# Modulation rows in four column tiles, and the second chunk's long-convolution taps moved out of the last gated-projection pairs

### What does this kernel compute?

```python
def adaln_params(cond, w, b):                  # cond (N, D), w (D, 6 D)
    mod = (jax.nn.silu(cond) @ w + b)[:, None, :]
    return jnp.split(mod, 6, axis=-1)

def conformer_conv(h, w_in, b_in, dw_w, dw_b, ln_g, ln_b, w_out, b_out):
    a, gt = jnp.split(h @ w_in + b_in, 2, axis=-1)
    z = a * jax.nn.sigmoid(gt)
    z = depthwise_conv(z, dw_w, dw_b)          # 31 taps
    z = jax.nn.silu(layer_norm(z, ln_g, ln_b))
    return z @ w_out + b_out

def conv_ffn(h, w_up, conv_w, conv_b, w_down):
    z = depthwise_conv(h @ w_up, conv_w, conv_b)   # 3 taps
    gate, val = jnp.split(z, 2, axis=-1)
    return (jax.nn.silu(gate) * val) @ w_down
```

### What does the change do?

The condition vectors are held as 32 columns per row tile, of which 2 are filled and 30 are zero. The eight products of a group go to four tiles of 32 array columns (row tile k to column tile k mod 4), each of which accumulates two of them in its own 32 partitions of PSUM. ScalarE copies all 128 partitions, and the turning product contracts over 128 partitions with a constant that adds the four partial rows. Apart from this, CONV_B hands out 0, 0, 0 in place of 9, 10, 14 steps in the last three pairs of chunk B's glu, and the up pairs of the first three feed-forward groups of chunk A take 9 steps in place of 7. The cm stage keeps its steps.

```diff
--- before.py
+++ after.py
@@ -44,7 +44,7 @@
 CB = ZC + CTX - PAD
 LAG = 5
 CONV_A = (20, 16, 21, 16, 14, 21, 21, 17)
-CONV_B = (22, 22, 22, 22, 23, 9, 10, 14)
+CONV_B = (22, 22, 22, 22, 23, 0, 0, 0)
 
 
 VEC = {}
@@ -54,7 +54,7 @@
     at = 0
     for name, n in (("ada_b0", 48), ("ada_b1", 48), ("norm_g", 64), ("cmb_in", 16), ("dw_w", 8 * CW), ("dw_b", 8),
                     ("ln_g", 8), ("ln_b", 8), ("b_out", 8), ("cond", 16), ("sink", 16),
-                    ("cw0", 4 * 2 * FT), ("cw1", 4 * 2 * FT)):
+                    ("cw0", 4 * 2 * FT), ("cw1", 4 * 2 * FT), ("pick", 2)):
         VEC[name] = (at, n)
         at += n
     return at
@@ -206,8 +206,9 @@
         u_both = sb("u_both", [P, 2, GA], F32, rU)
         cgv = sb("cgv", [P, 2, GA], F32, rU + 8 * GA)
         ug, uv, cg, cv = u_both[:, 0], u_both[:, 1], cgv[:, 0], cgv[:, 1]
-        ada_row = sb("ada_row", [2, 2, 2 * P], F32, rU + 8 * GA)
-        assert rU + 8 * GA + 16 * P <= rT
+        ada_row = sb("ada_row", [P, 2, 2 * P], F32, rU + 8 * GA)
+        silu_c = sb("silu_c", [P, KT, 32], F32, rU + 8 * GA + 16 * P)
+        assert rU + 8 * GA + 16 * P + KT * 128 <= rT
         T = sb("T", [P, KT, GA], F32, rT)
         ada_slot = [sb(f"ada_slot{j}", [P, KT, 2 * P], F32, rS + 8192 * j) for j in range(2)]
         assert rT + KT * GB * 4 <= rS and rT + (KT - 1) * GA * 4 + MIX * 4 <= rS + 704
@@ -252,7 +253,6 @@
         vec_sb = sb("vec_sb", [P, NV], F32, take(NV * 4))
         cst = sb("cst", [P, 3, P], F32, take(3 * P * 4))
         bcst = sb("bcst", [P, 3, P], BF16, take(3 * P * 2))
-        silu_c = sb("silu_c", [P, KT, 2], F32, take(64))
         mod = [sb(f"mod{l}", [P, 2, 48], F32, take(384)) for l in range(2)]
         u_edge = sb("u_edge", [P, 2 * FT], F32, take(8 * FT))
         eps_t = sb("eps_t", [P, 1], F32, take(4))
@@ -434,6 +434,7 @@
 
         @block.gpsimd
         def _(pool):
+            nc.gpsimd.memset(silu_c[:], 0.0)
             nc.gpsimd.memset(eps_t[:], EPS).then_inc(eps_set, 1)
             pool.wait_ge(ada_used, ADA_FIRST)
             nc.gpsimd.memset(zA[:, :, 0:PAD], 0.0)
@@ -477,7 +478,7 @@
                 act.wait_ge(ada_used, g + 1)
                 if above_zero(g - 1):
                     act.wait_ge(ada_turned, g - 1)
-                A(ada_row[:, g % 2], PS[0:2, 6 + g % 2, 0:2 * P], ACT.Copy).then_inc(row_ready, 1)
+                A(ada_row[:, g % 2], PS[:, 6 + g % 2, 0:2 * P], ACT.Copy).then_inc(row_ready, 1)
 
             def squares(x, src, t):
                 if above_zero(x["s"]):
@@ -583,7 +584,7 @@
             act.wait_ge(const_loaded, 48)
             act.wait_ge(eps_set, 1)
             cond = vec_sb[:, VEC["cond"][0]:VEC["cond"][0] + 16].rearrange("p (k a) -> p k a", a=2)
-            A(silu_c[:], cond, ACT.Silu).then_inc(cond_ready, 1)
+            A(silu_c[:, :, 0:2], cond, ACT.Silu).then_inc(cond_ready, 1)
             for x in ph:
                 if "hosted" in x:
                     continue
@@ -1376,7 +1377,7 @@
                             if not first_of(i):
                                 zl(p - 1, i - 1)
                             if ln and gi < end:
-                                conv(3)
+                                conv(4)
                             if ln and gi == end:
                                 ln_early(ln, i)
                             dve.wait_ge(evacuated, 2 * q + 1)
@@ -1385,7 +1386,7 @@
                             conv3(ug, cg, gate_conv, gate_mid, p, f0 + i)
                             split(q + 1, 0)
                             if ln and gi < end:
-                                conv(4)
+                                conv(5)
                             if ln and gi == end:
                                 ln_late(ln, i)
                             if narrow and gi == 0:
@@ -1625,14 +1626,17 @@
                 if above_zero(g - 1):
                     pe.wait_ge(row_ready, g - 1)
                 for k in range(KT):
-                    last = MM(PS[0:2, 6 + g % 2, 0:2 * P], silu_c[:, k, :], weights[:, k, :], start=(k == 0), stop=(k == KT - 1))
+                    c0 = 32 * (k % 4)
+                    last = MM(PS[c0:c0 + 32, 6 + g % 2, 0:2 * P], silu_c[:, k, :], weights[:, k, :], start=(k < 4), stop=(k >= 4),
+                              tile_position=(0, c0))
                 last.then_inc(ada_used, 1)
 
             def ada_turn(g):
 
                 pe.wait_ge(row_ready, g + 1)
                 for r in range(2):
-                    last = MM(ada_sums(2 * g + r, 1), ada_row[:, g % 2, r * P:(r + 1) * P], ident[0:2, 0:2], start=True, stop=True)
+                    last = MM(ada_sums(2 * g + r, 1), ada_row[:, g % 2, r * P:(r + 1) * P], vec_sb[:, ds(VEC["pick"][0], 2)],
+                              start=True, stop=True)
                 last.then_inc(ada_turned, 1)
 
             def ada_group(g):
@@ -1933,7 +1937,8 @@
     dw = x["cm_dw_w"][0].reshape(CW, KT, P).transpose(2, 1, 0).reshape(P, KT * CW)
     vec = np.concatenate([cols(x["ada_b"][0]), cols(x["ada_b"][1]), cols(x["norm_g"]), cols(x["cm_b_in"][0]), dw,
                           cols(x["cm_dw_b"][0]), cols(x["cm_ln_g"][0]), cols(x["cm_ln_b"][0]), cols(x["cm_b_out"][0]), cond,
-                          np.broadcast_to(x["attn_sink"][0][None, :], (P, NQ)), conv_cols(0), conv_cols(1)], axis=1)
+                          np.broadcast_to(x["attn_sink"][0][None, :], (P, NQ)), conv_cols(0), conv_cols(1),
+                          np.tile(np.eye(32, 2, dtype=np.float32), (4, 1))], axis=1)
     xT = np.concatenate([x["x"][0], x["ctx"][0]]).T.reshape(KT, P, TOK).transpose(1, 0, 2)
     consts, masks, rope = shape_constants()
     arrays = {"xT": xT, "wstream": wstream, "adastream": adastream, "vec": vec, "consts": consts,
```

### Where does the old version spend its time?

How to read it: one execution, slowest core, us unless ns; L and a number is a source line. 1 busy time by engine, 2 the same in 40 slices (tenths; PEclk the granted TensorE clock), 3 DMA queues, 4 the chain that set the end, 5 groups by cost and what they waited for, 6 DMA issues and landing times. The chain is left out here.

```text
span 3142.5 us, 45091 instructions
## 1 busy us (share of the span) xinstructions
PE 2916.3 (93%) x17388; PEld 2530.8 (81%) x17388; DVE 2088.4 (66%) x2979; ACT 1284.3 (41%) x1888; POOL 124.9 (4%) x176
## 2 busy tenths in 40 slices
PE   7999989999999989999987589989899999999997
PEld 3777767899999989999975467767689899878785
DVE  3789988889876566655745546556467566684665
ACT  3222133533436353333432536656545334443332
POOL 0000000000000000000000003222100000000000
PEclk9999999999999999999998789989999999999998
DMA  6333332223222212223221120000032333333332
GB/s 245 126 135 137 135 130 88 74 88 94 74 88 68 74 61 87 81 87 94 74 82 59 41 67 1 1 1 1 16 92 81 94 88 100 94 92 120 96 95 85
DMA packets 66520, 263.14 MB, mean 84 GB/s; under 512 B 6960, under 2 KB 7216, under 8 KB 60080
## 3 DMA queue, kind: packets, MB, share of 16 engines
q1 hardware_dynamic: 58368, 213.17, 21.8%
q0 software_dynamic: 5760, 41.95, 3.7%
q10 hardware_dynamic: 2224, 5.69, 0.5%
HBM read 256.58 MB, written 4.19 MB: 83 GB/s over the span
## 5 line engine op out<-in xcount | busy, mean ns | idle before, releaser
L1600 PE MATMUL PS<-a_hi,w_hi 128*128 128x322 f32 (+7 forms) x3584 | 914.5, 324 | 81.6 <-DVE a_lo L1031 45.3
L1600 PE MATMUL PS<-a_lo,w_hi 128*128 128x322 f32 (+7 forms) x3584 | 898.7, 319 | 0.0
L1600 PE MATMUL PS<-a_hi,w_lo 128*128 128x322 f32 (+7 forms) x3584 | 898.3, 319 | 0.0
L1600 PEld LDWEIGHTS PS<-a_hi,w_hi 128*128 128x128 f32 x3584 | 610.7, 191 | 136.3 <-issue 56.6
L1600 PEld LDWEIGHTS PS<-a_lo,w_hi 128*128 128x128 f32 x3584 | 613.0, 191 | 25.3 <-issue 2.1
L1600 PEld LDWEIGHTS PS<-a_hi,w_lo 128*128 128x128 f32 x3584 | 611.1, 191 | 25.2
L956 DVE TENSOR_TENSOR w_lo<-raw,w_hi 128x1024 fp32r<-128x1024 f32 (+2 forms) x380 | 443.2, 1171 | 227.4 <-ACT w_hi L473 220.6
L473 ACT ACTIVATE w_hi<-raw 128x1024 fp32r<-128x1024 f32 (+2 forms) x380 | 385.8, 1016 | 1.6 <-DVE zB L1468 1.4
L1600 PE MATMUL PS<-z_hi,w_hi 128*128 128x320 f32 (+1 forms) x1056 | 300.8, 339 | 30.0 <-DVE z_lo L1345 27.9
L1600 PE MATMUL PS<-z_hi,w_lo 128*128 128x320 f32 (+1 forms) x1056 | 298.6, 337 | 0.0
L1600 PE MATMUL PS<-z_lo,w_hi 128*128 128x320 f32 (+1 forms) x1056 | 298.4, 337 | 0.0
(11 more groups left out here) (243 smaller groups left out, 3332.0 us busy)
## 6 DMA issues: line engine op xcount, KB each, us to landing
raw<-wstream SPq DMA_DIRECT2D x380, 512.0 KB, 3.6
ada_slot<-adastream POOLq DMA_DIRECT2D x40, 1024.0 KB, 5.3
ada_first<-adastream SPq DMA_DIRECT2D x4, 2048.0 KB, 20.3
h<-xT SPq DMA_DIRECT2D x1, 2640.0 KB, 15.3
h<-xT ACTq DMA_DIRECT2D x1, 2480.0 KB, 11.6
out<-h ACTq DMA_DIRECT2D x1, 2048.0 KB, 9.3
out<-h SPq DMA_DIRECT2D x4, 512.0 KB, 2.8
rope_sb<-rope ACTq DMA_DIRECT2D x1, 1024.0 KB, 5.1
```

The lines of the kernel that those rows point to most:

```text
L1600: last = MM(PS[:, 2 * j + m, 0:n], wt[:, j, k, :], mv[:, k, m * n:(m + 1) * n], start=(k == 0 and p_ == 0), stop=(k == tiles - 1 and p_ == 2))
```

### How fast was the old version?

| | before |
|---|---|
| median of 3 runs | 3151.08 us (3143.76 to 3152.97) |
| the profiled execution, its own time | 3144.25 us |
| its span in the trace | 3142.5 us |
| mean granted TensorE clock | 0.968 of full speed |
| PE busy | 2916.3 us (93%) |
| VectorE (DVE) busy | 2088.4 us (66%) |
| ScalarE (ACT) busy | 1284.3 us (41%) |
| modulation-row products (L1628, out of ada_slot) | 151.9 us in 640 records, 392 ns mean |

### Did it help?

Change in run time: -1.4%.

| | before | after |
|---|---|---|
| median | 3150.63 us (3143.76 to 3152.97, 4 runs) | 3104.65 us (3103.41 to 3104.71, 4 runs) |
| profiled execution: own time, span | 3144.25, 3142.5 us | 3104.6, 3102.8 us |
| mean granted TensorE clock | 0.968 | 0.955 |
| PE busy, DVE busy | 2916.3, 2088.4 us | 2812.3, 2085.7 us |

The change made the kernel faster by 46 us; the ratio is 0.9857 (95% interval 0.984 to 0.9874). The two profiled executions differ by 39.7 us only: the executions of the kernel before lie in two groups, near 3143 us and at 3150 to 3154 us, and its profile is one of the first group.

The account below looks back on a forecast made before the run. TensorE was taken to bound the two gated projections, with VectorE close behind. The terms summed as 16 + 5 + 9 + 4 + 3 - 3 = 34 us, so 3151 - 34 = 3117 us, range 3096 to 3142.

Parts of the forecast that it names:

- Length of a group: Modulation-row group of 3.62 us: about 2.0 us removed, as each fp32 product's second record waits for the same tile.
- the lower bound of a quarter: Modulation-row group: 0.9 us if all four column tiles overlap; the other bound was 3.62 us, no overlap.
- The group behind a pair: Gated projections: this row group covers the gate product and VectorE's split for the next pair; only 1.2 us can go.
- The group between a pair's units: Gated projections, the row group inside a pair: gives 1.6 us of TensorE's 2.8 us per pair.
- a cap from VectorE's idle time: Gated projections: VectorE's idle time caps the gain at about 2 us per pair in the first, 1 us in the second.
- The rows behind the cap: Profile windows of the two gated projections: VectorE idle 12.9 and 5.35 us in 100.
- the first five pairs: Chunk B's gated projection: 1 us gained in each of five pairs, 5 us.
- The last three pairs: Chunk B's gated projection: they also lose 33 taps of 0.89 us; 3 us gained each, 9 us.
- Start: Start of the kernel, TensorE's first eight groups: 3 us gained.
- Ahead of the output projection: Row group of 6.02 us before the output projection, with its successor: 4 us gained.
- Feed-forward: Taps return, two per up pair, 1.8 us in 14.3 us; VectorE just about full, cost 3 us.
- chunk A's pairs: First gated projection: about 2 us gained per pair, 16 us for eight.

### Why the prediction held, and where its parts were off

The forecast was 3117 us with a range of 3096 to 3142; measured were 3104.65 us. The way and the order of size were right. The main cause of the gain is the shorter modulation-row group: its sixteen records took 1.07 us in place of 3.62 us, since products in four column tiles run at the same time. With two tiles a group took 1.92 us. With the rows changed and the convolution steps left where they were the kernel took 3098.67 us, and with only the steps moved 3152.97 us against 3152.1. The rows are the whole gain, and the moved steps took about 6 us of it away.

**Length of a group.** The forecast took 2.0 us, because the two records of each fp32 product would wait for each other in one tile. That step failed: a group took 1.07 us, so no such wait showed, and the lower bound of a quarter (0.9 us) was met but for 0.2 us. The Trainium skill, TensorE: Matmul & The Clock Gate, Part 3, tells of 2.38 times for three column tiles; the trace agrees in kind, with 3.4 times for four.

**What shows of it.** 48 groups times 2.55 us are 122 us of TensorE's time, of which 47 us reached the end with the rows alone, by the traces. The group behind a pair covers ScalarE's evacuation, VectorE's product and its split. The forecast let only 1.2 us of it go, and that nearly held: TensorE now waits 1.68 us behind most pairs of chunk A, so that about 0.9 of the 2.55 us count. The group between a pair's units counted in full, as the other 2.8 of the 3.7 us that a pair lost. In chunk A the pair fell from 23.2 to 19.5 us, 3.7 us; the forecast had 2, a cap from VectorE's idle time. This is the step that was furthest off (16 us for eight pairs against 23.3 us in the seven pair steps behind the first pair). The rows behind the cap, at 200 to 400 us, lie mostly in chunk B's stage, whose pairs carry more convolution steps. In chunk B the first five pairs gave 9.3 us where 5 were forecast. The first of them gave 3.8 us, nearly as much as a pair of chunk A, and the four others 1.4 us each, near the 1 us of the cap: with the taps made half as wide the stage became 10 us shorter, so VectorE does bound it.

**The last three pairs.** The forecast gave them 9 us for the 33 steps taken away. That reading was wrong: they went from 82.5 to 79.9 us, which is 2.6 us, and with the steps put back they took 80.0 us. These pairs wait for the layer norm's chain, in which VectorE lay idle 6.7 and 10.0 us in the kernel after.

**Start.** 3 us forecast, 6.7 us measured to the end of the first pair. Before, the norm's chain waited for TensorE's last turning product (VectorE idle 1.43 us until then, at 49.38 us). Now TensorE is done some 10 us sooner, VectorE takes the same step at 44.12 us without a wait, and TensorE waits 10.51 us in place of 5.55 for a_lo, the low part of the activations.

**Ahead of the output projection.** 4 us forecast, 2.3 us measured. The groups there ran at half clock, 1.93 us each, behind a wait of 7.41 us.

**Feed-forward.** A loss of 3 us forecast, 6.7 us measured. VectorE's share rose from 87.39 to 92.56 us in 100, still not full, but what counts is the moment at which the last pair's low part is ready. The three waits at the turns from up to down grew by 3.5 us, and the lower clock behind the second and third of them added 3.2 us.

**The clock.** No term of the forecast had it. TensorE gained idle time, and its granted clock fell from 0.97 and 0.98 to 0.90 and 0.91 in the two projections and from 0.86 to 0.61 ahead of the output projection. A row group took 1.93 us at 1.2 GHz in place of 1.07 us at 2.4 GHz. With filler products in the 7.41 us wait the clock there was 1.00 and the stretch was 5.5 us shorter, though the kernel as a whole won only 2.2 us, since half clock lasted longer in the feed-forward. With two tiles in place of four the clock stayed at 0.95 and 0.97, and the kernel was only 6.3 us slower, although 41 us more of TensorE's time stood in it. The Trainium skill, TensorE: Matmul & The Clock Gate, section HAM oscillation, says that matmuls behind long idle waits start at the lower clock; the trace agrees behind the waits of 7.41 and 4.14 us, while waits of 1.57 and 2.6 us were followed by either level.

Term by term, in us won, by the traces (rounded):

| stretch | forecast | measured |
|---|---|---|
| start and first pair | 3 | 6.7 |
| chunk A's pairs | 16 | 23.3 |
| chunk B's first five pairs | 5 | 9.3 |
| chunk B's last three pairs | 9 | 2.6 |
| ahead of the output projection | 4 | 2.3 |
| join | none | 0.3 |
| feed-forward of chunk A | -3 | -6.7 |
| all the rest | none | 2.0 |
| sum | 34 | 39.7 |

The forecast's sum came near by luck as well: 15 us too little for the start, chunk A and chunk B's first pairs stand against 12 us too much for the last pairs, the output projection and the feed-forward. The median of the kernel before also lies 6 us above its profiled execution, which no term covers and no profile shows.

### What carries over to other kernels?

A product with few stationary columns can be spread over column tiles by splitting the contraction: partial sums lie in separate partitions, and a product that follows anyway can add them, so the saving costs no instruction. What it is worth is read position by position, by what the short product covers: here 47 of 122 us. When TensorE's work shrinks below what feeds it, look at the granted clock behind the new waits, and don't move other work out of stretches that wait for something else.

### What did the runs show of the hardware that I had not expected?

- Four column tiles, each with its own moving data of 128 rows and 256 columns in fp32, ran at once: 16 records in 1.07 us, against 1.92 us in two tiles and 3.62 us in one. Loading 32 columns in place of 2 took 110 ns in place of 85 ns and didn't show.
- A wait of about 4 us was followed by work at half clock: behind 4.14 us of waiting the first pair of matmuls was recorded at 0.89 us, the next at 0.72 us, and the usual 0.45 us came back only at 251 us. Timeline of the kernel after in chunk B's projection:

```profile
245.51 0.89 PE L1601 MATMUL PS<-a_hi,w_hi 128*128 128x310 f32 x2 [4.14 <-DVE w_lo L957]
...
246.19 0.72 PE L1601 MATMUL PS<-a_lo,w_hi 128*128 128x310 f32 x2
...
251.31 0.45 PE L1601 MATMUL PS<-a_hi,w_lo 128*128 128x310 f32 x2
```

- Shorter waits were followed by either level. In the kernel before, waits of 2.58, 2.59 and 2.59 us stood at the three turns of the feed-forward; the first was followed by matmuls of 0.73 us, the two others by matmuls of 0.45 us.
- In chunk B's projection pairs alternate: a long one of 23.4 us with the wait and the low clock, then a short one of 18.5 us, while VectorE's own load per pair hardly changes.
